# Adding up the squares for the norms on VectorE instead of GpSimd, in a four-layer kernel

**Profiler page.** How to read it: one execution, slowest core, us unless ns; L and a number is a source line. 1 busy time by engine, 2 the same in 40 slices (tenths; PEclk the granted TensorE clock), 3 DMA queues, 4 the chain that set the end, 5 groups by cost and what they waited for, 6 DMA issues and landing times.

```text
span 3300.2 us, 42517 instructions
## 1 busy us (share of the span) xinstructions
PE 3267.5 (99%) x15570; PEld 2655.9 (80%) x15570; DVE 2096.0 (64%) x3172; ACT 1265.2 (38%) x1985; POOL 148.2 (4%) x116
## 2 busy tenths in 40 slices
PE   8999999999999999999999999999999999999999
PEld 6788888787888888888878887787778888778777
DVE  5665656687776565634264676677757477676863
ACT  4333324444443344523132224524534222632641
POOL 3000000001030000000020000100003000000000
PEclk9999999999999999999999999999999999999999
DMA  5333436677776666756453454545557354545445
GB/s 175 118 126 110 136 127 193 217 248 258 266 260 207 191 207 186 250 172 210 148 166 121 145 166 157 186 135 179 176 170 256 113 169 131 194 152 182 164 165 204
DMA packets 302095, 588.80 MB, mean 178 GB/s; under 512 B 64280, under 2 KB 111128, under 8 KB 301888
## 3 DMA queue, kind: packets, MB, share of 16 engines
q1 hardware_dynamic: 301888, 586.09, 53.9%
HBM read 453.77 MB, written 132.20 MB: 178 GB/s over the span
## 4 chain that ended last, share of the span: by engine, by line
PE 90%; DVE 5%; ACT 2%; DMA 1%; DVEq 1%; issue 1%; SPq 0%; ACTq 0%
PE bank L559 67%; PE bank L558 13%; PE bank L1596 1%; PE bank L1100 1%; DVE weights_low L471 1%; PE bank L736 1%; DVEq L2643 1%; PE bank L2012 1%; DVE arena L2035 1%; DVE arena L2030 1%; PE bank L1130 1%; PE bank L1452 1%; PE bank L1421 1%; PE bank L1608 1%; DMA arena<-ssd_acs 0%
## 5 line engine op out<-in xcount | busy, mean ns | idle before, releaser
L559 PE MATMUL bank<-act_high,weights_high 128*128 128x512 f32 x3584 | 1424.2, 397 | 16.5 <-DVE act_low L542 12.1
L559 PE MATMUL bank<-act_low,weights_high 128*128 128x512 f32 x3584 | 1400.7, 391 | 0.0
L471 DVE TENSOR_TENSOR weights_low<-weights_raw,weights_high 128x1024 fp32r<-128x1024 f32 x528 | 661.5, 1253 | 747.3 <-ACT weights_high L402 735.7
L402 ACT ACTIVATE weights_high<-weights_raw 128x1024 fp32r<-128x1024 f32 x528 | 558.0, 1057 | 1480.9 <-PE bank L559 1240.2
L559 PE MATMUL bank<-act_high,weights_low 128*128 128x512 f32 x3584 | 962.9, 389 | 0.0
L559 PEld LDWEIGHTS bank<-act_high,weights_high 128*128 128x128 f32 x3584 | 675.3, 188 | 167.7 <-DVE act_low L542 12.5
L559 PEld LDWEIGHTS bank<-act_high,weights_low 128*128 128x128 f32 x3584 | 672.8, 188 | 140.0
L559 PEld LDWEIGHTS bank<-act_low,weights_high 128*128 128x128 f32 x3584 | 675.6, 189 | 135.9 <-issue 1.2
L558 PE MATMUL bank<-weights_high,act_high 128*128 128x512 f32 x640 | 255.5, 399 | 6.8 <-DVE stream_out L484 6.8
L558 PE MATMUL bank<-weights_high,act_low 128*128 128x512 f32 x640 | 251.1, 392 | 0.0
L2110 DVE SCALAR_TENSOR_TENSOR residual_in<-residual_in,arena 128x512 f32<-128x512 f32 x240 | 182.1, 759 | 20.5 <-issue 1.9
(11 more groups left out here) (323 smaller groups left out, 2539.1 us busy)
## 6 DMA issues: line engine op xcount, KB each, us to landing
weights_raw<-in_w_all SPq DMA_DIRECT2D x528, 512.0 KB, 3.6
convert_in<-mix SPq DMA_DIRECT2D x80, 256.0 KB, 4.6
fm_b<-stream_out SPq DMA_DIRECT2D x72, 256.0 KB, 3.3
mix<-arena SPq DMA_DIRECT2D x64, 256.0 KB, 3.1
x_part<-stream_out SPq DMA_DIRECT2D x48, 256.0 KB, 4.6
residual_in<-x_part SPq DMA_DIRECT2D x48, 256.0 KB, 5.7
x<-stream_out SPq DMA_DIRECT2D x48, 256.0 KB, 5.6
convert_in<-x SPq DMA_DIRECT2D x48, 256.0 KB, 4.0
```

What stands on the lines that cost most here:

```text
L402: e.activation(WH[:, t % 3, :], RAW[:, t % 3, :], ACT.Copy).then_inc(wh_ready, 1)
L471: e.tensor_tensor(WL[:, t % 3, :], RAW[:, t % 3, :], WH[:, t % 3, :].bitcast(F32), ALU.subtract).then_inc(wl_ready, 1)
L559: return e.matmul(bank[s][:, :], a[:, s * P:(s + 1) * P], h, start=start, stop=stop)
```

**Old kernel.**

| what | before |
|---|---|
| time, median of 3 runs | 3301.12 us (3300.58 to 3301.68) |
| the profiled execution: its time, its span | 3302.1 us, 3300.2 us |
| TensorE (PE) busy | 3267.5 us (99%) |
| VectorE (DVE) busy | 2096.0 us (64%), 3172 instructions |
| ScalarE (ACT) busy | 1265.2 us (38%) |
| GpSimd (POOL) busy | 148.2 us, 116 instructions |
| additions of squares on GpSimd (line 460) | 74, 123.8 us, 1673 ns each |
| copies of the first square on GpSimd (line 458) | 6, 5.8 us |
| mean granted clock of TensorE | 0.998 of full speed |

**Task.**

```python
def rms_norm(x, g):
    xf = x.astype(jnp.float32)
    y = xf * lax.rsqrt(jnp.mean(xf * xf, axis=-1, keepdims=True) + EPS)
    return (y * g.astype(jnp.float32)).astype(x.dtype)

for l in range(DEPTH):
    h = rmsnorm(x, norm_w[l])
    proj = jnp.einsum("bsd,de->bse", h, w_in[l])
    ...
    y_ssd = rmsnorm(y * jax.nn.silu(z), norm_w)        # in ssd_branch
    ...
    y = jnp.concatenate([y_ssd, y_cfm, y_att], axis=-1)
    x = x + jnp.einsum("bse,ed->bsd", y, w_out[l])
```

**Change tried.** The additions (and the copy that begins each sum) move from GpSimd's program into VectorE's. For the layers' norms VectorE makes them right behind the low half of the same tile; for the state space heads it makes them in the step in which GpSimd did. The drain moves from behind each addition to the place before it. ScalarE still makes the squares, and the two buffers and the semaphores are the same; GpSimd keeps only its steps in other parts.

```diff
@@ -450,20 +450,15 @@
             e.activation(SQ[:, n % 2, :], x, ACT.Square).then_inc(sq_ready, 1)
 
 
-        def add_pool(e, n, acc, first):
+        def add_dve(e, n, acc, first):
             e.wait_ge(sq_ready, n + 1)
             if first:
                 if n in SQ_AFTER:
                     e.wait_ge(*SQ_AFTER[n])
                 e.tensor_copy(acc, SQ[:, n % 2, :]).then_inc(sq_added, 1)
             else:
+                e.drain()
                 e.tensor_tensor(acc, acc, SQ[:, n % 2, :], ALU.add).then_inc(sq_added, 1)
-            e.drain()
-
-        def convert_pool(e, n):
-            _, ph, k = CONVS[n]
-            if ph in NORMED:
-                add_pool(e, SQ_AT[ph] + k, ACC[:, :], k == 0)
 
 
         def weights_dve(e, t):
@@ -543,6 +538,8 @@
                                        ).then_inc(conv_lo, 1)
             else:
                 e.tensor_tensor(HL[:, k, :], x, hi, ALU.subtract).then_inc(conv_lo, 1)
+            if ph in NORMED:
+                add_dve(e, SQ_AT[ph] + k, ACC[:, :], k == 0)
 
 
         def unit_pe(e, t):
@@ -1987,16 +1984,6 @@
                 square_act(e, SQ_AT[f"ssd{l}"] + k, sd_y[:, k % 2, :])
             yield
 
-        def ssd_pool(e, l, h):
-            yield
-            yield
-            yield
-            yield
-            yield
-            if h % 2:
-                add_pool(e, SQ_AT[f"ssd{l}"] + h // 2, ACC[:, :], h == 1)
-            yield
-
         def ssd_pe(e, l, h):
             t, k = l * 16 + h, h // 2
             yield
@@ -2047,6 +2034,8 @@
                 e.drain()
                 e.tensor_tensor(y, y, sd_z[:, k % 2, :], ALU.mult).then_inc(*sd_yd.mark("y"))
             yield
+            if h % 2:
+                add_dve(e, SQ_AT[f"ssd{l}"] + k, ACC[:, :], h == 1)
             yield
 
 
@@ -2617,7 +2606,7 @@
             for h in range(16):
                 stage(f"ssd{l}_{h}", place(at0 + 48 + h, 6), sp=lambda e, l=l, h=h: ssd_sp(e, l, h),
                       pe=lambda e, l=l, h=h: ssd_pe(e, l, h), act=lambda e, l=l, h=h: ssd_act(e, l, h),
-                      dve=lambda e, l=l, h=h: ssd_dve(e, l, h), pool=lambda e, l=l, h=h: ssd_pool(e, l, h))
+                      dve=lambda e, l=l, h=h: ssd_dve(e, l, h))
             add_stat(f"ssd{l}", at0 + 70)
             free = [at0 + t for t in [*range(17, 25), *range(29, 33), *range(37, 41), *range(45, 48), *range(66, 87)]]
             for i in range(4):
@@ -2737,9 +2726,7 @@
         @block.gpsimd
         def _(e):
             take, finish = stages(e, "pool")
-            for t in range(-1, NU):
-                for n in BY_SLOT.get(t, ()):
-                    convert_pool(e, n)
+            for t in range(NU):
                 take(t)
             finish()
```

**After the run.** Run time stayed within half a per cent, up by 0.20%.

The changed kernel takes 3308.38 us (median of 13 runs, 3307.08 to 3309.90), the kernel before 3301.68 us beside it (13 runs). The ratio is 1.0020, with a 95% interval of 1.0013 to 1.0027: slower by 6.7 us, and outside the forecast range of 3296 to 3305 us.

A forecast was written before the change was run, and what follows sets the result against it. TensorE was taken to bound the kernel, busy for 3267.5 of 3300.2 us. The forecast was 3301.1 less 1.1 us won (0.9 and perhaps 0.2), or 3300.0 us, between 3296.0 and 3305.0.

The forecast's parts named there:

- 0.9 and 0.2 us won at the first layer's start: TensorE's waits for scaled conversions: 0.9 us won before its first matmul, perhaps 0.2 us at the later wait.
- the size of the wait: In the state space heads, VectorE was to wait 0.4 us for ACT's square, ready at 2115.67 against 2115.29.
- The prediction's balance for a pair: In the heads: 0.4 us wait plus 0.69 us addition, against about as much gained where GpSimd no longer runs beside.
- that VectorE had a lead over TensorE there: VectorE, idle for 1204 us, leads TensorE; a delay costs only once it outlasts that lead.
- The prediction's strongest way to slower: The 16 additions behind the heads, 1.07 us each, hold up VectorE's feed of TensorE: 17 us, 3318 us; slower 0.11.
- The addition costs 0.69 us on VectorE: An addition of this shape takes a plain subtraction's 0.69 us on VectorE; 80 are 55 us at most.
- the forecast 1.0 us: Each scaled conversion on VectorE, 1.77 us in the median, wins back 1.0 us without GpSimd's addition beside it.
- TensorE's waits for the conversions themselves: TensorE waits 12.1 us in all for these conversions, 11.9 us before its first matmul; none at other layers' starts.

**Why the prediction was wrong.**

The prediction was 3300.0 us, no change, from 0.9 and 0.2 us won at the first layer's start and nothing anywhere else. The change made the kernel 6.7 us slower (ratio 1.0020, 1.0013 to 1.0027).

**The main cause is the place of 16 of the 80 additions.** In the state space heads the addition stands on VectorE ahead of work that the next step of the loop needs, and it waits for a square that ScalarE makes last in its slot (the group of steps between two units). With all 80 additions on VectorE and these 16 moved behind the other heads' steps of the same slot, the kernel took 3292.41 us and not 3308.38 us, 9.4 us faster than the kernel before (0.9969, 0.9959 to 0.9980). With these 16 left on GpSimd, and VectorE made to wait for the square at the same place without adding, the time rose from 3292.56 to 3311.06 us. There the wait also brought VectorE's multiplication beside GpSimd's addition, which stretched it from 1.49 to 2.53 us, so how much of the loss is the wait's own isn't separated.

**The step that failed: the size of the wait.** The prediction put VectorE's wait for the square at 0.4 us, read at one place of the heads, where a weight subtraction ended at 2115.29 and the square at 2115.67 us. That place isn't typical: just before, at 2111.67 us, VectorE had taken four results out of TensorE's banks, where they lie until then (2.48 us; such a step is called an eviction), and was late by that. In the changed kernel this pair waits 0.49 us, as forecast, but the three pairs of heads ahead of it wait 2.95 us each, and so do three in the fourth layer (the addition at 2879.74 us is one of them). The pair that the prediction read:

```profile
2114.79 0.69 DVE L461 TENSOR_TENSOR square_sum<-square_sum,squares 128x512 f32<-128x512 f32 x1 [0.49 <-ACT squares L450]
```

The prediction's balance for a pair was 0.4 us of wait and 0.69 us of addition against about as much won, or nothing. Measured, it was 1.53 us more wait than before (2.95 less the 1.42 us that VectorE had waited for the exponentials anyway) and 0.87 us for the addition and the gap behind it, against 0.93 us won: 1.47 us lost. The trace before held the number: in the round from 2872.41 us the multiplication began at 2876.02 us, and the square, in ScalarE's rows of the same stretch, ended only at 2877.45 us, behind the exponentials and the weights' high half:

```profile
2874.14 1.85 ACT L1978 ACTIVATE arena<-arena 128x128 f32<-128x128 f32 x6
2875.89 1.04 ACT L402 ACTIVATE weights_high<-weights_raw 128x1024 fp32r<-128x1024 f32 x1
2876.84 0.61 ACT L450 ACTIVATE squares<-arena 128x512 f32<-128x512 f32 x1
```

GpSimd could wait for that square at no cost: it had been idle for 10.72 us before this addition.

**The second step that failed: that VectorE had a lead over TensorE there.** It is idle for 36% of the span, and the prediction took that idle time as slack. In the heads VectorE and ScalarE form a loop (subtraction, exponentials, multiplication, next subtraction), and idle time inside a loop is part of its length. A round of two heads took 12.01 us against TensorE's 13.40 us, so VectorE made good 1.4 us a round of what it had fallen behind while it waited for a load (7.57 us in the fourth layer's heads); it hadn't caught up when TensorE came to the next eviction, and TensorE waited there already, 2.3 and 2.8 us in the two groups. With rounds of 13.48 us nothing is made good. The waits become 6.7 and 6.8 us, with another 0.6 us in the third layer and 1.8 us in the fourth. Three rounds of 1.47 us are 4.4 us, against the 4.4 and 4.0 us by which the two waits grew. The prediction's strongest way to slower named the right place, 16 additions that hold up VectorE's feed of TensorE; but it charged each with 1.07 us on TensorE's path (17 us, for 3318 us) and counted no gain in the layers.

**The clock adds a little.** After the wait of 6.8 us TensorE ran at half its clock. The granted clock by stretches of the changed kernel, third number from the end of each row, behind the busy times of PE, PEld, DVE, ACT and POOL (1.00 is full speed):

```profile
2896.00:2900.00 4.00, 0.62 (x3) 0.19 (x1) 3.39 (x8) 3.34 (x11) 0.00 (x0) 0.92 0.00 0
2900.00:2903.00 3.00, 0.00 (x0) 0.00 (x0) 2.68 (x6) 0.80 (x4) 0.00 (x0) 0.50 0.57 203
2903.00:2906.00 3.00, 2.56 (x6) 2.11 (x7) 3.00 (x5) 3.00 (x10) 0.00 (x0) 0.50 0.62 234
2906.00:2910.00 4.00, 4.00 (x11) 3.07 (x11) 3.17 (x7) 0.60 (x2) 0.00 (x0) 0.55 0.39 133
2910.00:2914.00 4.00, 4.00 (x22) 2.25 (x22) 1.24 (x2) 3.84 (x11) 0.00 (x0) 1.00 0.00 0
```

TensorE had been idle since 2896.6 us; when it went on at 2903.44 us its matmuls were 0.43 us apart, at 1.2 GHz, and 0.23 us apart before the wait, at 2.4 GHz. From 2903.44 to 2910 us that cost about half the stretch, 3 us. But the clock fell before the change too, behind the wait of 2.79 us that ended at 2898.30 us (0.77 and 0.73 in the stretches from 2896 to 2903 us). The same 16 matmuls behind the wait took 5.28 us before (2898.30 to 2903.58 us) and 6.62 us after (2903.44 to 2910.06 us), so the change costs 1.34 us here by the clock. In the third layer's heads they took 5.40 us before and 5.07 us after, so nothing is lost there. Together with the longer waits, 1.81 and 4.03 us, this makes 7.2 of the 7.7 us that are lost between the fourth layer's sum and the end of its heads.

**What held, and what was too small.** The addition costs 0.69 us on VectorE, as forecast. The scaled conversion wins the forecast 1.0 us back in the median, but in the mean over all 64 only 0.6 us (86.2 us in all before, 47.8 us after), since some were not stretched before. The Trainium skill, "SBUF — State Buffer", section "Who interferes with whom", says that VectorE and GpSimd share one pair of ports to SBUF, which is an exclusive lock, and that an instruction of VectorE with two SBUF inputs contends for it with one of GpSimd that reads SBUF. The trace agrees: the conversion, which reads two tiles in SBUF, took 1.77 us in the median and 1.86 us at most beside GpSimd's additions and takes 0.745 us (0.755 us at most) without them.

The first matmul starts at 10.22 us instead of 11.93 us. Of these 1.7 us, 0.8 us belong to that profile and not to the change, since VectorE's first weight subtraction begins at 7.15 instead of 7.96 us, ahead of any addition; 0.9 us are left, as forecast. But the prediction looked only at TensorE's waits for the conversions themselves. At the start of the third layer TensorE had waited 3.1 us for an eviction that stood in VectorE's program behind stretched work (just ahead of it a conversion took 1.78 us and a weight subtraction 2.28 us); this wait is gone (0.6 us in all for this line after). By the third layer's sum TensorE was 6.4 us ahead. With the layers' additions alone on VectorE the kernel takes 3292.56 us (0.9970, 0.9959 to 0.9982), 9.3 us faster: on VectorE 64 of the 80 additions are a gain.

**What stays open.** With the heads' additions alone on VectorE the kernel takes 3313.26 us, 11.4 us slower. This loss less the 9.3 us that the layers' additions win makes 2.2 us, and the whole change lost 6.7 us. The intervals of the two measurements leave the 2.2 us uncertain by some 6 us either way (an estimate), so the difference may be noise. From the third layer's sum to the end of the second group of heads the two kernels with these additions where the change puts them lose about the same by the traces (12.9 us in the changed kernel, 12.6 us in this one); if the difference is real, it would lie in how much of the layers' gain is kept, and no run tells why. Open too is how the loss in the heads is shared between the wait for the square and the addition itself: by the length of the rounds it takes both to make VectorE's round longer than TensorE's, and no run has, at that place, the one without the other and without GpSimd's addition beside it.

**What to carry to other kernels.**

Work that moves to a busier engine brings its wait with it, and on an in-order engine that wait stops everything that stands behind: find, in several rounds of the trace, when the operand is ready beside when the engine would come to it, and put the work behind that time. A stretch in which two engines wait for each other has no slack, however idle each is; compare the length of its round with the round of the engine that sets the end. Taking GpSimd's elementwise work away can pay by what runs beside it: here VectorE was busy for 16 us less although it took on the work.

**What the runs showed of the hardware that was not expected.**

GpSimd's addition also stretches instructions of VectorE that read only one tile in SBUF: four subtractions of the heads' decays, 128x128 with a scalar for each partition, took 1.81 us beside it and 0.88 us alone. And a multiplication of 128x1280 elements grew by 1.04 us (1.49 to 2.53 us) beside one addition of 1.29 us.
